# Input tokens loaded ahead of the first modulation weights, and the transposes of the normalised tokens moved forward, in a two-part trunk step

## The edit

The tokens are loaded before `ada0`. Their transposes no longer wait for the modulation: the raw transposes are copied from PSUM to `h1T` and modulated there, in place. Five of the eight are written ahead of `modulation(2)`, one behind it, two behind the transposes of the modulation rows. `ada4` is loaded behind `ada3`, ahead of `lruw`, the rest of the constants and `win1`, and `modulation(4)` stands ahead of the projection's products on the high half. DVE modulates three tiles of each half and ACT one, where each had two. The slots and the filler matmuls (`spin`) are set anew.

```diff
-FRONT = ["ar0", "ar2", "ada_a0", "xt0", "xt1", "xt2", "xt3", "zP0", "ar1", "ar3", "zP4", "ada_a1",
-         "xt4", "xt5", "xt6", "xt7", "zP1", "xlC", "xlD", "ar4", "cC", "cD", ...
+FRONT = ["ar0", "xt0", "xt1", "xt2", "xt3", "xt4", "ar2", "xt5", "ada_a0", "xt6", "xt7", "zP0",
+         "ar1", "ar3", "zP4", "ada_a1", "ar4", "zP1", "xlC", "xlD", "cC", "cD", ...
-EARLY = (0, 1, 2, 3, 0, 1, 2, 3, 0, 2, 1, 3, 0, 2, 1, 3)
+EARLY = (0, 1, 2, 3, 1, 2, 0, 3, 1, 2, 0, 3, 1, 2, 0, 3, 1)
+H1_VECTOR = (0, 1, 2)
...
# SyncE
-            ring("ada0", a["w_ada"][0])
             load("x0", xtok[:, 0:3, :], x_dram[:, 0:3, :])
             load("x1", xtok[:, 3:TT, :], x_dram[:, 3:TT, :])
+            load("consts", consts[:, 0:P], a["consts"][:, 0:P])
+            ring("ada0", a["w_ada"][0])
             ring("ada2", a["w_ada"][2])
-            load("consts", consts[:, 0:P], a["consts"][:, 0:P])
             ring("win0", a["w_in"][0])
             ring("ada1", a["w_ada"][1])
             ring("ada3", a["w_ada"][3])
+            sp.wait_ge(filled, filled_count(f"xt{KD - 1}"))
+            ring("ada4", a["w_ada"][4])
             load("lruw", lruw, a["lruw"].rearrange("p (k n) -> p k n", k=8))
             sp.wait_ge(loaded["consts"], 16)
             load("consts", consts[:, P:NCONST], a["consts"][:, P:NCONST])
             ring("win1", a["w_in"][1])
-            sp.wait_ge(filled, filled_count(f"xt{KD - 1}"))
-            ring("ada4", a["w_ada"][4])
             ring("ada5", a["w_ada"][5])
# TensorE
-            spin(22, 3)
+            spin(56, 3)
             pe.wait_ge(s_scond, 1)
             modulation(0)
-            spin(44, 3)
+            spin(6, 3)
+            pe.wait_ge(loaded["consts"], 16)
+            pe.wait_ge(s_xhat, TT)
+            for k in range(5):
+                tokens_T(k)
             modulation(2)
-            pe.wait_ge(loaded["consts"], 16)
+            tokens_T(5)
             modulation_T("ada_a0", (0, 2))
-            pe.wait_ge(s_xhat, TT)
-            for k in range(4):
-                tokens_T(k)
+            tokens_T(6)
+            tokens_T(7)
...
             z_job("zP0", (0, 0), (1, 0))
             modulation(1)
...
             modulation_T("ada_a1", (1, 3))
-            for k in range(4, KD):
-                tokens_T(k)
+            modulation(4)
...
             z_job("zP1", (0, 1), (1, 1))
             z_tail(0)
-            modulation(4)
             z_tail(1)
# ScalarE
             def modulate(k):
-                o = take(act, f"xt{k}")
-                A(h1T[:, k, 0:NLAT], o[:, 0:NLAT], ACT.Identity, bias=ada[:, k, 0:1], scale=mod1[:, k, 0:1])
...
+                x = h1T[:, k, :]
+                wait_drained(act, f"xt{k}")
+                A(x[:, 0:NLAT], x[:, 0:NLAT], ACT.Identity, bias=ada[:, k, 0:1], scale=mod1[:, k, 0:1])
...
             take_rows(0)
+            for k in (0, 2, 4):
+                keep_tokens(k)          # h1T[:, k, :] = the slot of xt{k}
             take_rows(2)
+            keep_tokens(6)
             act.wait_ge(s_mod1, 1)
-            modulate(0)
-            modulate(2)
+            modulate(3)
...
             act.wait_ge(s_mod1, 2)
-            modulate(4)
-            modulate(6)
+            modulate(7)
# VectorE
+            for k in (1, 3, 5):
+                keep_tokens(k)
...
-                modulate(4 * i + 1)
-                modulate(4 * i + 3)
+                for k in H1_VECTOR:
+                    modulate(4 * i + k)
+                if i == 0:
+                    keep_tokens(7)
```

More of the change, by code:

```diff
@@ L98 @@
 Z_PAIRS = ("xl", "c", "xs", "gl", "b", "uf")
-FRONT = [(n, 1) for n in ("ar0", "ar2", "ada_a0", "xt0", "xt1", "xt2", "xt3", "zP0", "ar1", "ar3", "zP4", "ada_a1",
-                          "xt4", "xt5", "xt6", "xt7", "zP1", "xlC", "xlD", "ar4", "cC", "cD", "l00r", "l00i", "ar5",
+FRONT = [(n, 1) for n in ("ar0", "xt0", "xt1", "xt2", "xt3", "xt4", "ar2", "xt5", "ada_a0", "xt6", "xt7", "zP0",
+                          "ar1", "ar3", "zP4", "ada_a1", "ar4", "zP1", "xlC", "xlD", "cC", "cD", "l00r", "l00i", "ar5",
                           "xsA", "xsB", "xsC", "xsD", "l01r", "l01i", "ar6", "glA", "glB", "glC", "glD", "ar7",
@@ L451, in build @@
         s_aact = sem("early_act")
-        s_sq1 = sem("x_squares")
+        s_sq1 = sem("x_squares_then_h1_by_scalar")
         s_rstd1 = sem("rstd1_ready")
-        s_xhat = sem("xhat_ready")
+        s_xhat = sem("xhat_then_h1_by_vector")
         s_mod1 = sem("mod1_ready")
@@ L588, in take_T, with wait_h1 @@
             return copy(probT_ctx[p % 2][:, h % 2, :], psum[:, t_slot(i), 0:NCTX])
+        def wait_h1(eng, half, k=None):
+            if k is None or k in H1_VECTOR:
+                done = len(H1_VECTOR) if k is None else H1_VECTOR.index(k) + 1
+                eng.wait_ge(s_xhat, TT + len(H1_VECTOR) * half + done)
+            if k is None or k not in H1_VECTOR:
+                eng.wait_ge(s_sq1, TT + half + 1)
         def wait_filled(eng, name):
@@ L908, in z_product @@
                     if p < 2 and n in (0, 1):
-                        wait_drained(pe, f"xt{HK * n + k}")
+                        wait_h1(pe, n, k)
                     ins = mm(dst, w_n[:, k, :], z_mix0[:, k // 2, k % 2, :] if n == 4 else x[:, k, :],
@@ L1498, in modulate, with keep_tokens @@
             def modulate(k):
-                o = take(act, f"xt{k}")
-                A(h1T[:, k, 0:NLAT], o[:, 0:NLAT], ACT.Identity, bias=ada[:, k, 0:1], scale=mod1[:, k, 0:1])
-                A(h1T[:, k, NLAT:NT], o[:, NLAT:NT], ACT.Identity, bias=ada[:, k, 1:2],
-                  scale=mod1[:, k, 1:2]).then_inc(drain(f"xt{k}"), 1)
+                x = h1T[:, k, :]
+                wait_drained(act, f"xt{k}")
+                A(x[:, 0:NLAT], x[:, 0:NLAT], ACT.Identity, bias=ada[:, k, 0:1], scale=mod1[:, k, 0:1])
+                A(x[:, NLAT:NT], x[:, NLAT:NT], ACT.Identity, bias=ada[:, k, 1:2],
+                  scale=mod1[:, k, 1:2]).then_inc(s_sq1, 1)
             take_rows(0)
+            def keep_tokens(k):
+                A(h1T[:, k, :], take(act, f"xt{k}")[:, 0:NT], ACT.Copy).then_inc(drain(f"xt{k}"), 1)
+            for k in (0, 2, 4):
+                keep_tokens(k)
             take_rows(2)
+            keep_tokens(6)
             act.wait_ge(s_mod1, 1)
@@ L1844, in take_modulation, with keep_tokens @@
                 dve.wait_ge(s_asum, summed[0])
+            def keep_tokens(k):
+                v.tensor_copy(h1T[:, k, :], take(dve, f"xt{k}")[:, 0:NT]).then_inc(drain(f"xt{k}"), 1)
+            for k in (1, 3, 5):
+                keep_tokens(k)
             def modulate(k):
[L1847 to L1850, removed]
+                x = h1T[:, k, :]
+                wait_drained(dve, f"xt{k}")
+                v.tensor_scalar(x[:, 0:NLAT], x[:, 0:NLAT], mod1[:, k, 0:1], ada[:, k, 0:1], ALU.mult, ALU.add)
+                v.tensor_scalar(x[:, NLAT:NT], x[:, NLAT:NT], mod1[:, k, 1:2], ada[:, k, 1:2],
+                                ALU.mult, ALU.add).then_inc(s_xhat, 1)
             early = ada[:, 0:16, :].rearrange("p (g m) c -> p g m c", g=2)
@@ L1859, in _ @@
                 dve.wait_ge(s_mod1, i + 1)
-                modulate(4 * i + 1)
-                modulate(4 * i + 3)
+                for k in H1_VECTOR:
+                    modulate(4 * i + k)
+                if i == 0:
+                    keep_tokens(7)
             lo_t, hi_t = slice(0, HT), slice(HT, NT)
             high4 = h1T[:, HK:KD, :].rearrange("p (a b) n -> p a b n", a=2)
-            wait_drained(dve, *[f"xt{k}" for k in range(HK, KD)])
+            wait_h1(dve, 1)
             dve.wait_ge(s_h1m, 1)
@@ L2555, in _ @@
             z_mix(1, 0)
-            wait_drained(pool, *[f"xt{k}" for k in range(HK)])
+            wait_h1(pool, 0)
             low4 = low.rearrange("p (a b) n -> p a b n", a=2)
```

## The computation

```python
mod = silu(cond) @ w_ada + b_ada            # 6 x 1024 numbers for c, and 6 x 1024 for c_ctx
sh1, sc1, g1, sh2, sc2, g2 = split(mod, 6)
h = rmsnorm(x, norm1_g) * (1 + sc1) + sh1   # latent tokens by mod(c), context tokens by mod(c_ctx)
z = h @ w_in                                # Fourier, RG-LRU, short convolution, attention inputs
...                                         # four mixers, gates, output projection, residual
h = rmsnorm(x, norm2_g) * (1 + sc2) + sh2
x = x + g2 * hier_moe(h)                    # 32 experts, top 2 of one group of 8
```

## Where the time went without the edit

| | before |
|---|---|
| time, median of 3 runs | 1049.16 us (1048.89 to 1049.83) |
| the profiled execution: time, span | 1048.91 us, 1047.1 us |
| PE busy | 987.6 us, 94% of the span |
| DVE, POOL, ACT busy | 49%, 25%, 22% |
| first two fortieths of the span (52 us): PE busy, DMA busy | 8 and 9 tenths; 9 and 8 tenths |
| chain that ended last: PE, DMA, DVE | 78%, 12%, 3% |

### One profiled run, no edit

How to read it: one execution, slowest core, us unless ns; L and a number is a source line. 1 busy time by engine, 2 the same in 40 slices (tenths; PEclk the granted TensorE clock), 3 DMA queues, 4 the chain that set the end, 5 groups by cost and what they waited for, 6 DMA issues and landing times.

```text
span 1047.1 us, 11724 instructions
## 1 busy us (share of the span) xinstructions
PE 987.6 (94%) x4316; PEld 589.1 (56%) x4316; DVE 514.2 (49%) x1017; ACT 231.0 (22%) x464; POOL 266.9 (25%) x270
## 2 busy tenths in 40 slices
PE   8999999999899899999999999999999997878794
PEld 7666566655566577777777777645584332322231
DVE  3478651245655246467576555528673332322222
ACT  3223430134555211111111111112111212212121
POOL 0333210112540225355273344100011211211211
PEclk9999999999999999999999999999989998989898
DMA  9844455000000371312213311274389999999995
GB/s 370 336 158 177 132 210 211 1 6 2 1 1 1 101 291 51 101 51 69 83 51 101 130 61 61 90 292 141 121 332 361 320 404 399 399 426 398 403 408 146
DMA packets 37769, 193.65 MB, mean 185 GB/s; under 512 B 7674, under 2 KB 12602, under 8 KB 27856
## 3 DMA queue, kind: packets, MB, share of 16 engines
q1 hardware_dynamic: 32944, 182.31, 45.4%
q0 software_dynamic: 4624, 10.06, 3.9%
q10 hardware_dynamic: 144, 0.52, 0.1%
HBM read 185.50 MB, written 14.09 MB: 191 GB/s over the span
## 4 chain that ended last, share of the span: by engine, by line
PE 78%; DMA 12%; DVE 3%; issue 3%; ACT 2%; SPq 1%; POOL 0%; POOLq 0%; DVEq 0%; ACTq 0%
PE psum L1162 23%; PE psum L910 7%; PE psum L1196 7%; PE psum L1380 7%; PE psum L1238 7%; DMA r_bv<-in_w_e 4%; DMA r_w<-in_w_e 3%; PE psum L1396 3%; PE psum L1004 3%; DMA r_w<-in_w_ada 3%; PE psum L1083 3%; PE psum L1111 2%; PE psum L1124 2%; DMA r_w<-h_scratch,tab 2%; PE psum L1033 2%
## 5 line engine op out<-in xcount | busy, mean ns | idle before, releaser
L1162 PE MATMUL psum<-r_h,r_w 128*128 128x320 f32 x512 | 143.6, 433 | 0.0
L2678 POOL TENSOR_TENSOR r_w<-r_w 128x512 f32<-128x512 f32 x64 | 84.8, 1332 | 215.7 <-PE psum L1162 159.8
L1162 PEld LDWEIGHTS psum<-r_h,r_w 128*128 128x128 f32 x512 | 97.1, 190 | 40.6 <-issue 0.3
L1162 PE MATMUL psum<-r_ys,r_w 128*128 128x320 f32 x384 | 111.2, 432 | 0.0
L1162 PEld LDWEIGHTS psum<-r_ys,r_w 128*128 128x128 f32 x384 | 73.0, 190 | 30.4
L1671 ACT ACTIVATE r_bv<-r_bv 128x320 f32<-128x320 f32 x64 | 30.1, 470 | 238.8 <-DVE r_bv L2211 238.8
L2706 POOL DMA_INDIRECT out_y<-r_bv,tab x17 | 26.8, 1577 | 204.1 <-DVE r_bv L2475 189.1
L1238 PE MATMUL psum<-r_w,r_bv 128*128 128x512 f32 x160 | 72.2, 597 | 0.0
L2220 DVE TENSOR_TENSOR r_t<-psum,r_t 128x320 f32<-128x320 f32 x112 | 52.2, 483 | 9.3 <-PE psum L1196 8.0
L2197 DVE SCALAR_TENSOR_TENSOR r_t<-r_bv,r_t 128x320 f32<-128x320 f32 x48 | 46.8, 974 | 1.2 <-ACT r_bv L1671 1.2
L2211 DVE TENSOR_TENSOR sqbuf<-psum,r_bv 128x320 f32<-128x320 f32 x32 | 15.7, 492 | 64.4 <-PE psum L1162 64.4
(11 more groups left out here) (464 smaller groups left out, 2014.4 us busy)
## 6 DMA issues: line engine op xcount, KB each, us to landing
r_a<-in_w_ada SPq DMA_DIRECT2D x8, 2048.0 KB, 8.1
r_w<-in_w_gate SPq DMA_DIRECT2D x32, 512.0 KB, 4.7
r_a<-in_w_e SPq DMA_DIRECT2D x6, 2048.0 KB, 32.0
r_c<-in_w_e SPq DMA_DIRECT2D x5, 2048.0 KB, 31.3
r_c<-in_w_e SPq DMA_DIRECT2D x8, 1024.0 KB, 34.9
r_w<-in_w_e SPq DMA_DIRECT2D x4, 2048.0 KB, 34.5
r_ys<-in_w_e SPq DMA_DIRECT2D x4, 2048.0 KB, 36.7
r_bv<-in_w_e SPq DMA_DIRECT2D x4, 2048.0 KB, 36.9
```

The lines of the kernel that those rows point to most:

```text
L1162: ins = mm(gate_bank(u, n), w[:, k, :], x[:, k, :], start=(k == 0), stop=(k == HK - 1))
L2678: g.tensor_tensor(w_mix[n], x, y, op).then_inc(s_wm, 1)
```

## Timing with the edit

Change in run time: +0.31%.

The changed kernel is slower: 1052.27 us, median of 9 runs (1049.15 to 1053.33), beside 1048.79 us (1045.11 to 1049.83) for the kernel before; ratio 1.0031, 95% interval 1.0019 to 1.0043. So the loss is 0.17 to 0.34%, about 1.7 to 3.6 us. The profiled execution took 1049.15 us (span 1047.3 us), the fastest of its nine, so the end of its span says little; up to 160 us it shows where time was lost.

What follows compares the result with a forecast made beforehand. Up to 37 us the kernel was taken as load-bound on modulation chunk 3; 0.8 us from the earlier start plus 1.85 us from chunk 4, less 0.3 us slip, gave 2.35 us and 1046.8 us, range 1045.7 to 1048.6.

Steps and rivals of the forecast that it cites:

- a sum of 2.35 us: Between 37 and 58 us: 0.8 us from the earlier start plus 1.85 us from chunk 4, less 0.3 us low-half slip.
- the earlier start of the high products: After chunk 3: high tiles already in SBUF, so TensorE begins the high products near 44.3 us, not 45.12; gains 0.8 us.
- Chunk 3 still lands near 37 us, so that the change of order in front gains nothing.: Up to 37 us: the same bytes precede chunk 3's landing in a queue busy 0.98 of the time; gains nothing.
- The low half may slip by 0.3 us.: Before 37 us: chunk 2 behind five transposes and tile 3 behind another ACT copy may cost 0.3 us.
- the way to the other side: After chunk 0's later landing: three microseconds' slip ends at 1050 us, or 1051.5 with chunk 4 late; slower overall 0.08.
- Chunk 4 hides in the wait for the high half, 1.85 us.: Chunk 4, landing at 42.1 us, fills the hole before the high products, taking its 1.85 us at 58.31 off the chain.
- Behind that TensorE sets the pace, and VectorE has time for the gates' input.: After the high products: the convolution, finished at 66.27 us before, starts some 1.5 us earlier, so recurrent gates need not wait.
- Later stages keep what TensorE gains.: Stages after the gates hang on TensorE's progress and keep the gain, 2.35 us.

## Afterwards

### Why the prediction was wrong

The forecast was 1046.8 us, 0.22% faster, by a sum of 2.35 us gained in the stretch from 37 to 58 us. The kernel became 0.17 to 0.34% slower. The main cause is that the change puts work of GpSimd and work of VectorE side by side at two places, and the two engines block each other there. GpSimd's part is its weight mixings, the sums and differences of projection weights. With these mixings moved away at both places, and everything else of the change kept, the kernel took 1045.29 us, ratio 0.9978 (0.9966 to 0.9991), where the change as it is took 1048.86 us, ratio 1.0017 (1.0003 to 1.0030), on the same chip: 3.6 us. The forecast's sum then nearly came out, at 2.2 us instead of 2.35, by chunk 5: 1.1 us from the earlier start of the high products (0.8 forecast), 1.85 us from chunk 4, less 0.8 us of slip in the low half (0.3 forecast). That it comes so close is partly luck, as two of the three terms were off and cancelled.

- *Chunk 3 still lands near 37 us, so that the change of order in front gains nothing.* The landing held (issued at 19.7 us, landed 17.3 us later), but it no longer counted. With the tokens first, chunk 0 lands at 15.9 to 17.6 us instead of 9.7, and from there transposes, chunk 2, modulation, projection and chunk 1 form one series without slack. It reached chunk 3 at 39.4 to 40.5 us.
- *The low half may slip by 0.3 us.* This step failed in size: the slip was 2.4 to 3.5 us. With the first mixings moved off, chunk 3 was worked on at 38.0 us, so about 0.9 us belongs to the series itself and 1.4 to 2.5 us to the collision at 27 to 30 us and what the clock did behind it. At that collision GpSimd starts when its weights land (27.0 to 27.3 us), as before, but VectorE's scale and shift now come 0.5 to 1.7 us later than before and meet it: operations of 0.17 us take up to 1.24 us, and one of 0.55 us takes 1.45. The forecast had priced the operations by their lone durations. It had named crowding behind chunk 0, up to three microseconds, as the way to the other side; the size came true, but crowding alone gives 0.9 us of it.
- *The clock.* Not in the forecast at all. TensorE is idle for 2.0 to 2.6 us behind this collision; in the four traces where the wait was 2.47 us or more (the changed kernel once, and three variants that leave the collision) the granted clock then fell from 2.4 to 1.2 GHz for some 3 us, and a job of 4.83 us took 6.2 to 6.3. With the wait filled, or the collision gone, it stayed up. The kernel before had no wait there.
- *Chunk 4 hides in the wait for the high half, 1.85 us.* Right: it ran at 44.92 us while the high tiles were scaled, and was gone from its old place. It was issued at 28.81 us instead of 44.43 and landed at 41.9 us, before TensorE came to it. The earlier start was real relative to chunk 3, and at 1.1 us larger than the 0.8 forecast, but it was eaten by the slip: the high products began at 46.71 us, not 44.3. With both collisions apart they began at 44.84 us.
- *Behind that TensorE sets the pace, and VectorE has time for the gates' input.* This is the step that failed outright. The gates did not wait, but the chunk behind them did: TensorE needed the PSUM slot that VectorE drains after its convolution. VectorE had less time than forecast even without a collision. Chunk 4 now stands ahead of the products that feed VectorE and not behind them, so the convolution began no earlier, where 1.5 us earlier was forecast: at 61.16 us instead of 59.33, and at 59.22 with both collisions apart. There the slot was free 0.6 us before TensorE came to chunk 5, where it had been free 3.3 us before in the old kernel. Then came the collision. A small load (`rows`), which GpSimd waited for until 68.24 us before, is now queued earlier (47.21 us instead of 60.59), as it stands in the queue behind chunk 5, and chunk 5 takes the place of chunk 4, which is done sooner. So GpSimd began the mixing of the third pair at 62.04 us instead of 69.98, in the middle of VectorE's convolution, whose steps then took 2.70, 1.36 and 1.44 us instead of 1.81, 0.35 and 0.56. TensorE waited 1.58 us for the slot. With that mixing held back until the convolution was done, the stretch from chunk 4 to chunk 5 shrank by 1.65 us, and the kernel took 1046.91 us beside 1050.47 us for the change as it is, a larger difference than the stretch explains.
- *Later stages keep what TensorE gains.* True of the shift: in every kernel it was the same at 161 and at 679 us. At the end the ratios are wider apart than the shifts. The changed kernel was 1.4, 1.1 and 2.1 us late at 679 us, but 3.5, 3.6 and 1.7 us slower in the medians of its three series. Two later stretches vary between traces. In the routing stage the clock falls for a while, and from the output projection to the first expert it is 102.3 us before, 102.9 to 103.1 in the changed kernel and in the variants without the filler and with the first mixings moved, 101.4 in the other three and 102.6 with both collisions apart. The rest, where the experts' weights are loaded, took 263.1 to 266.0 us in the ten traces, and longest in the one of the kernel before. Whether the change adds something there, or the traces drew differently, was not settled; it is over 2 us in two of the three series.

Both collisions fit one rule. The Trainium skill ("SBUF — State Buffer", section "Who interferes with whom") says that VectorE and GpSimd share a pair of SBUF ports, and that a VectorE operation with two inputs in SBUF contends with a GpSimd operation that reads SBUF. By the section "Summary: rules for kernel authors" of the same page of the Trainium skill the second one to issue "fully blocks" until the first finishes. The trace agrees: the 128x8 operation with two SBUF inputs ended 0.01 us after GpSimd's pair, while the reduction out of PSUM just ahead of it took 0.22 to 0.23 us in every trace, beside GpSimd or not. In the convolution the engines took turns: GpSimd's operation that began at 62.04 us, behind VectorE's, took 1.72 us instead of 1.27. The section on who interferes with whom says that `tensor_scalar` can enter a mode that takes both ports; in this kernel 512 columns of it out of SBUF took 0.55 us alone (0.81 out of PSUM before) and 1.45 or 1.41 beside GpSimd.

### What to carry to other kernels

Where VectorE and GpSimd both work out of SBUF, price an operation by what runs beside it at its new time. An operation of 0.2 us on the critical path can cost 1.2 us. A change of load order also changes when the idle engine starts: ask which wait had kept it out of the way, and if that was chance, replace it by a wait that is meant. Here that, and a new place for two of GpSimd's mixings, turned a change that lost 0.2 to 0.3% into one that gained 0.2%. Not every collision costs: in the kernel before, two VectorE operations of 1.5 us took 2.50 and 2.55 us beside GpSimd from 45.88 us on, and TensorE did not wait for them. Also ask what stands between the slow engine's work and the one who needs it: here moving a 1.85 us job away from there used up most of VectorE's slack.

### What the runs showed of the hardware that was not expected

- TensorE's clock fell behind a single wait. After waits of 2.02 and 2.05 us the granted clock was 1.00 from 31 to 34 us; after waits of 2.47, 2.48, 2.54 and 2.56 us it was 0.50 to 0.56 there. The transposes just ahead of the wait were the same in each. The Trainium skill ("TensorE: Matmul & The Clock Gate", section "Part 1: The HAM clock gate (the "warmup" mystery)") gives the two levels as 1.2 and 2.4 GHz; the rows of 0.50 and 1.00 agree.
- Moving scaled tiles from PSUM to SBUF made VectorE's scaling faster (0.55 and 0.34 us for 512 and 128 columns, against 0.81 and 0.40), but exposed it to GpSimd: out of PSUM the 512 columns took 0.81 us beside GpSimd as well as alone.
- Chunk 0 landed between 15.9 and 17.6 us in kernels whose loads ahead of it are the same, a spread of 1.7 us at the start.
